# GpSimd adds four of the eight squares of two RMS norms

## The diff under test

For the two norms GpSimd copies square 0 into `tmp[:, 1]` and adds squares 1, 2 and 3 to it; each of these four instructions releases a square buffer to ScalarE in place of TensorE's product. TensorE waits for all four, multiplies the sum with ones in one product and goes on with squares 4 to 7 as before. The other norms stay.

```diff
+            for name in (("ssq", 1), ("ssq", 2)):
+                acc = tmp[:, 1, 0:TOK]
+                for k in range(4):
+                    i = first_square[name] + k
+                    pool.wait_ge(sq_ready, i + 1)
+                    if k == 0:
+                        ins = pool.tensor_copy(acc, sq[:, i % 2, 0:TOK])
+                    else:
+                        pool.wait_ge(sq_used, squares_used[name] + k)
+                        ins = pool.tensor_tensor(acc, acc, sq[:, i % 2, 0:TOK], ALU.add)
+                    ins.then_inc(sq_used, 1)
...
+            def added_squares(name, added, n):
+                pe.wait_ge(drained[bank_of[name]], nth_of[name])
+                pe.wait_ge(sq_used, squares_used[name] + added)
+                pe.matmul(bank(name)[:, 0:n], ones[:], tmp[:, 1, 0:n], start=True, stop=False)
+                nsq[0] += added
+                for k in range(added, KD):
+                    add_square(name, k, KD, n)
...
-                    square_sum(("ssq", 2 * L), KD, TOK)
+                    added_squares(("ssq", 2), 4, TOK)
...
-                square_sum(("ssq", 2 * L + 1), KD, n)
+                if L:
+                    square_sum(("ssq", 3), KD, n)
+                else:
+                    added_squares(("ssq", 1), 4, n)
```

## The computation

```python
def rmsnorm(x, g):
    xf = x.astype(jnp.float32)
    y = xf * lax.rsqrt(jnp.mean(xf * xf, axis=-1, keepdims=True) + EPS)
    return (y * g.astype(jnp.float32)).astype(x.dtype)

for i in range(DEPTH):
    ...
    p = split_proj(modulate(rmsnorm(x, g_mix_pre[i]), sh1, sc1) @ w_in[i])
    ...
    x = x + gt1 * rmsnorm(y_x, g_mix_post[i])
    ...
    x = x + gt2 * rmsnorm(ffn(modulate(rmsnorm(x, g_ffn_pre[i]), sh2, sc2)), g_ffn_post[i])
```

## The kernel as it stood

| | before |
|---|---|
| time, median of 3 runs | 1845.16 us (1844.68 to 1845.89) |
| the profiled execution: its time, its span | 1844.86 us, 1843.1 us |
| mean granted TensorE clock | 0.97 |
| PE busy | 1674.2 us (91%) |
| DVE busy | 936.2 us (51%) |
| ACT busy | 531.9 us (29%) |
| POOL busy | 5.0 us in 14 instructions |
| chain that ended last | PE 10%, DMA 7%, SP's queue 6% of the span |

### Its profile

One profiled execution on the slowest core, in us unless ns is written; L12 is line 12 of the kernel. 1 busy time (PEld: TensorE's weight loads), 2 busy tenths in 40 slices (PEclk: granted clock), 3 DMA queues, 4 the chain that ended last, 5 costly groups with the idle time before them and its releaser, 6 DMA issues. The chain is left out here.

```text
span 1843.1 us, 20564 instructions
## 1 busy us (share of the span) xinstructions
PE 1674.2 (91%) x8374; PEld 1138.5 (62%) x8374; DVE 936.2 (51%) x1292; ACT 531.9 (29%) x674; POOL 5.0 (0%) x14
## 2 busy tenths in 40 slices
PE   6999989999999999989999899988879989787876
PEld 3788666888888766977887687323238863232322
DVE  5678656444447665983787787202027851100102
ACT  5321335100000126233676576000016730000001
POOL 0000000000000000000000000000000000000000
PEclk9999999999999999999899999999889999999999
DMA  9320955222221353274899699799999979999996
GB/s 361 108 92 2 384 201 190 92 91 92 92 80 61 111 186 137 92 267 151 313 373 357 236 374 350 287 394 393 393 393 394 393 278 388 394 394 393 392 394 267
DMA packets 224119, 476.44 MB, mean 259 GB/s; under 512 B 10002, under 2 KB 33012, under 8 KB 223988
## 3 DMA queue, kind: packets, MB, share of 16 engines
q1 hardware_dynamic: 222176, 474.24, 70.2%
q10 hardware_dynamic: 1812, 0.41, 0.1%
HBM read 473.58 MB, written 1.05 MB: 258 GB/s over the span
## 5 line engine op out<-in xcount | busy, mean ns | idle before, releaser
L1137 PE MATMUL ps<-ring,work 128*64 128x512 f32 x1120 | 274.9, 639 | 68.5 <-DMA ring<-in_e_w 68.5
L2225 DVE TENSOR_TENSOR mixT<-work,ps 64x256 f32<-64x256 f32 x70 | 29.7, 424 | 433.1 <-ACT work L1620 432.0
L1137 PEld LDWEIGHTS ps<-ring,work 128*64 128x64 f32 x1120 | 87.4, 146 | 229.6 <-issue 229.2
L1744 DVE TENSOR_TENSOR ring_rounded<-ring,hT_rounded 128x2048 fp32r<-128x2048 f32 x84 | 191.6, 2288 | 28.4 <-ACT hT_rounded L1637 21.4
L771 PE MATMUL ps<-ring_rounded 128*128 128x512 f32 (+1 forms) x472 | 171.9, 364 | 1.4 <-DVE ring_rounded L1744 1.1
L1637 ACT CAST hT_rounded<-ring 128x2048 fp32r<-128x2048 f32 x84 | 159.8, 1910 | 42.0 <-issue 24.0
L773 PE MATMUL ps<-ring_rounded 128*128 128x512 f32 (+1 forms) x408 | 145.2, 356 | 0.0
L773 PE MATMUL ps<-mixT_rounded,ring_rounded 128*128 128x512 f32 x328 | 127.6, 389 | 0.0
L1163 PE MATMUL ps<-ring,mixT 128*64 128x512 f32 x560 | 125.7, 593 | 0.0
L771 PE MATMUL ps<-mixT_rounded,work_rounded 128*128 128x512 f32 x304 | 118.3, 389 | 0.0
L772 PE MATMUL ps<-hT_rounded,work_rounded 128*128 128x512 f32 x304 | 118.3, 389 | 0.0
(11 more groups left out here) (269 smaller groups left out, 2675.6 us busy)
## 6 DMA issues: line engine op xcount, KB each, us to landing
ring<-in_e_w SPq DMA_DIRECT2D x336, 1024.0 KB, 14.1
ring<-in_w_mod SPq DMA_DIRECT2D x24, 2048.0 KB, 11.1
ring<-in_w_in SPq DMA_DIRECT2D x12, 2048.0 KB, 8.7
ring<-in_w SPq DMA_DIRECT2D x22, 1024.0 KB, 7.9
ring<-in_w_out SPq DMA_DIRECT2D x4, 2048.0 KB, 15.4
ring<-in_w SPq DMA_DIRECT2D x4, 2048.0 KB, 7.9
ring<-in_w SPq DMA_DIRECT2D x2, 1536.0 KB, 9.7
mixT<-in_ctx SPq DMA_DIRECT2D x2, 512.0 KB, 4.2
```

Of the source, the lines that this page charges most:

```text
L1137: ins = pe.matmul(acc[H * w:H * w + H, :], x[:, k, 0:H], piece_words(e, b, 2 * half + w)[:, kk * BLK:(kk + 1) * BLK], start=(k == 0), stop ...
L1744: return dve.tensor_tensor(dst, src, high, ALU.subtract)
L2225: dve.tensor_tensor(hid[H * q:H * q + H, b % 2, 0:256], esg[H:2 * H, b % 2, cols], ps[2 + b % 2][H:2 * H, cols], ALU.mult).then_inc(hid_re ...
```

## Timing with the edit

Run time went up by 1.0%.

The changed kernel takes 1863.22 us (median of 5 runs, 1862.35 to 1865.64) against 1845.03 us for the kernel before (5 runs, 1844.59 to 1845.89): 18.2 us slower, ratio 1.0102 with a 95% interval of 1.0088 to 1.0116. The profiled execution took 1863.22 us, with a span of 1861.4 us and a mean granted clock of 0.96.

The account below looks back on a forecast made before the run. Both norms were taken as chains that TensorE waits out, so their delay delays the end. Turns between VectorE and GpSimd gave 1845.2 + 6.2, cut a little for partial overlap to 1850.5 us, range 1846.3 to 1857.

Parts of the forecast that it names:

- that the two engines would take turns: In both norms, GpSimd's SBUF reads alternate with VectorE's residual additions, making VectorE's rows 3.8 us later; given 65%.
- it would be shut out: In both norms, VectorE's train of additions keeps GpSimd out instead of taking turns; about 12 us, no chance given.
- the prediction's sum with turns: VectorE's last row plus 3.8 and 2.0 us: TensorE free at 310.8 and 696.1 us, together 6.2 us lost.
- The products behind the sum: TensorE's product of the sum and the work on squares 4, 6 and 7 behind it: about 4.8 us at the old pace.
- The addition was put at 1.1 us: Each GpSimd add of a square in the norms: estimated 1.1 us, as it reads two words for each written.
- the copy was put at 0.5 us: GpSimd's first instruction in each norm, the copy of square 0: 0.5 us.
- 4.2 us with the waits between them: GpSimd's four instructions in each norm: 3.8 us of work, 4.2 us with waits, from the first square's end.
- 2.5 us were predicted: Without hindrance between the engines, GpSimd's chain frees TensorE 1.2 us late in the dense layer's norm, 1.3 in layer 1's.

## Looking back

### Why the prediction was wrong

The prediction was 1850.5 us with a range up to 1857 us; it is 1863.22 us. The direction was right; the loss of 5.3 us that was forecast is under a third of the 18.2 us measured.

**Main cause.** GpSimd could not read SBUF while VectorE ran its residual additions back to back, with both inputs in SBUF. Its first instruction, a copy that takes 0.61 us once it starts behind them, took 6.18 us in the dense layer's norm and 4.78 us in layer 1's, ending both times 0.48 us after VectorE's last row. That is 9.7 of the 18.9 us by which the two norms grew. When GpSimd was made to start only behind the last row, the copy took 0.61 us and the kernel 1861.4 us. With waits for GpSimd put into VectorE's train the copy took 0.77 us and the stretches from the first square to TensorE's next work fell by 5.4 and 3.6 us.

**The step that failed: that the two engines would take turns.** The sum rested on VectorE and GpSimd alternating, with VectorE's rows 3.8 us later. VectorE's rows were not late at all: from its first residual addition to its last it took 8.51 us before and 8.50 after. GpSimd got no turn between the nine instructions that VectorE started after the copy's own start at 300.53 us, one every 0.60 us, each 0.68 us long. That it would be shut out was named, with about 12 us, and left outside the sum; that figure, given without a sum, is 6 us short too. Turns came only in the kernels where VectorE waited for GpSimd. There, with TensorE kept busy, the dense stretch was 12.3 us, just what the prediction's sum with turns gives (TensorE free at 310.8, first square at 298.54), and layer 1's was 12.2 us against 10.8, where VectorE first stood still for 1.8 us.

Why GpSimd is shut out in one kernel and gets its turns in the other is not shown. That VectorE's next instruction starts before the one ahead has ended doesn't explain it: it did so in both (303.51 us against 303.58 in the kernel with turns), and in that one GpSimd's additions went in between all the same, after VectorE had once stood idle for 0.57 us.

The Trainium skill, "SBUF — State Buffer", section "Who interferes with whom", says that a VectorE instruction with two SBUF inputs contends with a GpSimd instruction that reads SBUF and not with one that only writes it. By that rule, the trace agrees on both halves: with the copy replaced by a memset of the same size, which reads nothing, that ran in 0.53 us inside the train, and the first addition behind it took 6.16 us. The same page of the Trainium skill, section "SBUF: two separate sides", gives the shared ports to whichever instruction starts first, for the whole of it, while the other blocks. For VectorE the trace agrees: an 8-column instruction that took 0.17 us before took 1.12 us behind one of GpSimd's additions. For the copy it does not, and the measurement decides: its record starts ahead of nine VectorE instructions, and all nine ran first. That it takes two inputs in SBUF on VectorE's side rests on the page; no run here changed VectorE's instructions.

**The term that was missing: TensorE's clock.** The products behind the sum were priced at the pace of the kernel before, 4.8 us. They took 7.4 and 7.5 us, because TensorE had stood still for 10.4 and 9.0 us and was granted 0.50, its 1.2 GHz level, in the 3 us behind the first of these waits. With TensorE kept busy on a constant, the clock stayed at 1.00 in the dense layer's norm and the same work took 4.74 us. That makes 5.4 us in the two norms. Keeping TensorE busy gave back 2.6 us of it in the dense layer's norm and 1.6 us in layer 1's, where its extra work ran on 1.3 us past the sum; the 2.7 us put down to the clock there are an estimate by the same 4.74 us. A wait of 6.0 us was enough too. In the kernel before TensorE waited for each square by itself, 0.8 us at most, and was granted 1.00 throughout.

**GpSimd's own time.** The addition was put at 1.1 us and took 1.27 us, with one each 1.41 us; the copy was put at 0.5 us and takes 0.61. The four together take 4.85 us where the sum had 4.2 us with the waits between them, 1.3 us more in the two norms. The Trainium skill, "GPSIMD Engine Reference", section "Instruction dispatch", puts the floor of a two-input instruction at 2.5 cycles an element, which at its 1.2 GHz gives 1.07 us for 512 elements, an estimate; the measured 1.26 to 1.30 us lie above it. The same section of the Trainium skill's page tells of a load of about 6 us at the first call of a freshly loaded kernel. A copy of 6.18 us at its first use looks like that and was not: started behind VectorE's rows, the first copy took 0.61 us.

**The account.** Over both norms: 9.7 us shut out, 5.4 us of low clock, and 3.8 us of GpSimd's work in front of TensorE's instead of beside it, of which 2.5 us were predicted. Sum 18.9 us, and the kernel lost 18.2. These are the places where the time went, not what each gives back: with those waits in VectorE's train, its own last rows came 3.9 and 5.1 us later. What is not settled is the work behind the norms: from the start of GpSimd's next instruction, an iota, to the end it took between 1005.8 and 1017.0 us in the profiles of kernels that are the same there. So with those waits and TensorE kept busy the kernel still took 1860.4 us, although of all the variants it reached that iota first.

### What to carry to other kernels

Before moving elementwise work to GpSimd, look at what VectorE runs in that stretch: if it is a back-to-back train of instructions with two SBUF inputs, as in both norms here, GpSimd's reads may wait for the whole train, and an instruction of 0.6 us then costs what is left of the train. A product that TensorE makes while it would wait anyway costs little, and it breaks up the wait; taking it away saves nothing there and may leave a lower clock for what follows the longer wait. When a chain of small steps is replaced by one sum that must be complete first, price the steps behind the sum at the clock that the wait will leave.

### What the runs showed of the hardware that was not expected

- A GpSimd copy that read SBUF was shut out for 5.6 us while nine VectorE instructions started, with VectorE not slowed at all. Once VectorE had stood idle for 0.57 us in a wait for the copy, the two alternated over GpSimd's next three additions, also between VectorE instructions that followed each other without idle time, 1.75 us for VectorE's 0.68 us instruction. What decides between the two ways stays open.
- The profile counts the time shut out as GpSimd's busy time: the copy stands there with 6.18 us, and the releaser of ScalarE's wait is GpSimd. Only a row of the same form elsewhere, or its end against VectorE's last instruction, tells waiting from work.
- TensorE came out of waits of 6.0, 9.0 and 10.4 us with records of a product at 1.06 us and more, against 0.59 us, and got its upper level back some microseconds into the products: the four behind the sum (eight records) took 4.49 us in one run and 5.47 us in another, against 3.79 us with the clock held. In layer 1's norm the clock also fell to 0.50 for 2.7 us with no such wait, at the start of the products with a constant: TensorE had been busy for 3.1 of the 5.3 us before and was busy throughout the 2.7.
